# Dilated attention on one core: the scores of a block's three groups in one batch

**Profile.** The page is one execution under the profiler, slowest core; times in us unless marked ns, Lnnn a source line. Parts: engine busy times, 40 slices in busy tenths (PEclk is TensorE's granted clock), DMA queues, the critical chain, the costliest instruction groups (busy, mean ns, idle before and its releaser), DMA issues.

```text
span 2474.4 us, 33363 instructions
## 1 busy us (share of the span) xinstructions
PE 2397.1 (97%) x11866; PEld 1924.9 (78%) x11866; DVE 1696.9 (69%) x2479; ACT 1134.8 (46%) x2012; POOL 961.9 (39%) x768
## 2 busy tenths in 40 slices
PE   7999999999999998999899999999999999999997
PEld 6777777777678876777788888788778878887885
DVE  7455457676356775455778888768978888886655
ACT  6534254332146664324444444444654444445444
POOL 1111003342055872223456555333445555651211
PEclk9999999899999998999999999999999999999999
DMA  4332325444497426355223233497532232227764
GB/s 179 111 102 92 103 78 171 135 154 130 168 322 250 135 67 234 120 221 223 103 107 111 107 115 115 150 304 244 176 122 103 108 121 104 110 95 260 228 193 143
DMA packets 190116, 378.16 MB, mean 153 GB/s; under 512 B 17136, under 2 KB 61184, under 8 KB 180736
## 3 DMA queue, kind: packets, MB, share of 16 engines
q1 hardware_dynamic: 189952, 376.04, 44.7%
HBM read 252.00 MB, written 123.98 MB: 152 GB/s over the span
## 4 chain that ended last, share of the span: by engine, by line
PE 49%; DVE 7%; ACT 2%; issue 2%; DMA 1%; SPq 0%; POOL 0%; ACTq 0%; DVEq 0%; POOLq 0%
PE ff_bank L78 14%; PE ff_bank L80 14%; PE ff_bank L79 14%; PE op_bank L70 2%; PE op_bank L72 2%; PE op_bank L71 2%; DVE ff_y_gate L2947 2%; DVE ff_ring L2960 2%; DVE ff_ring L2908 1%; DVE ff_b_lo L2902 1%; ACT ff_y_gate L2748 1%; DMA op_mix_in<-mix_t 0%; ACT ff_ring L2763 0%; ACT ff_e L2725 0%; DVE ff_u L2929 0%
## 5 line engine op out<-in xcount | busy, mean ns | idle before, releaser
L79 PE MATMUL ff_bank<-ff_b_lo,ff_ring 128*128 128x512 f32 x1232 | 480.8, 390 | 0.0
L78 PE MATMUL ff_bank<-ff_b_hi,ff_ring 128*128 128x512 f32 x1056 | 416.7, 395 | 18.0 <-ACT ff_e L2725 11.6
L80 PE MATMUL ff_bank<-ff_b_hi,ff_ring 128*128 128x512 f32 x1056 | 412.7, 391 | 0.0
L70 PE MATMUL ip_bank<-ip_x_hi,ip_w_hi 128*128 128x512 f32 x736 | 307.2, 417 | 12.7 <-DVE ip_x_lo L721 12.7
L71 PE MATMUL ip_bank<-ip_x_lo,ip_w_hi 128*128 128x512 f32 x736 | 290.5, 395 | 0.0
L72 PE MATMUL ip_bank<-ip_x_hi,ip_w_lo 128*128 128x512 f32 x736 | 289.9, 394 | 0.0
L79 PEld LDWEIGHTS ff_bank<-ff_b_lo,ff_ring 128*128 128x128 f32 x1232 | 232.0, 188 | 47.5 <-issue 0.5
L78 PEld LDWEIGHTS ff_bank<-ff_b_hi,ff_ring 128*128 128x128 f32 x1056 | 199.0, 188 | 74.5 <-issue 29.0
L78 PE MATMUL ff_bank<-ff_ring,ff_ring 128*128 128x512 f32 x616 | 242.4, 394 | 6.0 <-DVE ff_ring L2960 6.0
L80 PE MATMUL ff_bank<-ff_ring,ff_ring 128*128 128x512 f32 x616 | 240.4, 390 | 0.0
L79 PE MATMUL ff_bank<-ff_ring,ff_ring 128*128 128x512 f32 x616 | 240.3, 390 | 0.0
(11 more groups left out here) (317 smaller groups left out, 4957.6 us busy)
## 6 DMA issues: line engine op xcount, KB each, us to landing
ff_raw<-in_slabs SPq DMA_DIRECT2D x44, 1024.0 KB, 4.8
proj_t<-ip_staged SPq DMA_DIRECT2D x92, 256.0 KB, 2.8
a_t<-ff_y_val SPq DMA_DIRECT2D x44, 512.0 KB, 2.6
t_t<-ff_t_sum SPq DMA_DIRECT2D x88, 256.0 KB, 2.0
ff_raw_ring<-t_t SPq DMA_DIRECT2D x56, 256.0 KB, 3.9
ff_raw_ring<-s_t SPq DMA_DIRECT2D x52, 256.0 KB, 3.3
rp_tables<-in_rope SPq DMA_DIRECT2D x24, 512.0 KB, 4.5
ff_raw_ring<-in_w_down SPq DMA_DIRECT2D x46, 256.0 KB, 3.5
```

What stands on the lines that cost most here:

```text
L70: pe.matmul(out, w_hi[k], x_hi[k], start=(k == 0), stop=False)
L78: pe.matmul(out, w_hi, x_hi, start=first, stop=False, skip_group_check=resumed)
L79: pe.matmul(out, w_hi, x_lo, start=False, stop=False, skip_group_check=resumed)
L80: return pe.matmul(out, w_lo, x_hi, start=False, stop=last, skip_group_check=resumed)
```

**Timings so far.**

| what | number |
|---|---|
| device time, median of three (lowest, highest) | 2469.27 us (2466.57, 2472.48) |
| span of the profiled execution, first to last instruction | 2474.4 us |
| mean granted TensorE clock over the span | 0.988 of full speed |
| busy over the span: PE, DVE, ACT, POOL | 97%, 69%, 46%, 39% |
| attention, dilation 1 (16 turns), 658 to 776 us: PE, DVE, ACT busy | 114.4, 65.3, 55.3 of 118 us |
| attention, double turns (8), 778 to 832 us: PE, DVE, ACT busy | 54.0, 33.3, 40.6 of 54 us |
| one turn in the steady state: dilation 1, double, dilation 4 | 7.61, 6.98, 7.12 us |
| one group's exponentials (ScalarE): dilation 1, double, dilation 4 | 0.84, 1.14, 0.91 us |

**Task.**

```python
SEQ = 2048; SWA_HEADS = 6; HEAD_DIM = 64; SWA_BLOCK = 128
DILATED_PATTERNS = ((128, 1), (512, 4), (2048, 16))
...
def banded_causal_attention(q, k, v, span):
    '''q,k,v [N,L,H,hd]: query m attends keys m-span..m (span <= SWA_BLOCK) via 128-query blocks
    with (previous, current) key blocks. Returns o [N,L,H,hd] f32 and log-sum-exp [N,L,H] f32.'''
    N, L, H, hd = q.shape
    nb = -(-L // SWA_BLOCK)
    Lp = nb * SWA_BLOCK
    pad = ((0, 0), (0, Lp - L), (0, 0), (0, 0))
    q, k, v = (jnp.pad(t, pad) for t in (q, k, v))
    qb = q.reshape(N, nb, SWA_BLOCK, H, hd)

    def with_prev(t):
        tb = t.reshape(N, nb, SWA_BLOCK, H, hd)
        prev = jnp.pad(tb, ((0, 0), (1, 0), (0, 0), (0, 0), (0, 0)))[:, :-1]
        return jnp.concatenate([prev, tb], axis=2)

    kb, vb = with_prev(k), with_prev(v)
    s = jnp.einsum('nbqhd,nbkhd->nbhqk', qb, kb).astype(jnp.float32) * (hd ** -0.5)
    qi = jnp.arange(SWA_BLOCK)[:, None]
    kj = jnp.arange(2 * SWA_BLOCK)[None, :]
    dist = qi + SWA_BLOCK - kj
    blk = jnp.arange(nb)[:, None, None]
    valid = (dist >= 0) & (dist <= span) & (blk * SWA_BLOCK + kj - SWA_BLOCK >= 0)
    s = jnp.where(valid[None, :, None], s, -jnp.inf)
    m = jnp.max(s, axis=-1, keepdims=True)
    p = jnp.exp(s - m)
    denom = jnp.sum(p, axis=-1, keepdims=True)
    o = jnp.einsum('nbhqk,nbkhd->nbqhd', p / denom, vb.astype(jnp.float32))
    lse = (m + jnp.log(denom))[..., 0].transpose(0, 1, 3, 2)
    return o.reshape(N, Lp, H, hd)[:, :L], lse.reshape(N, Lp, H)[:, :L]

def dilated_attention(q, k, v):
    '''Each head attends, for every (window, dilation) pattern, to positions t, t-d, t-2d, ... t-window;
    positions are gathered by stride (residue classes mod d), outputs combined with weights
    proportional to each pattern's softmax denominator. q,k,v [B,S,H,hd].'''
    B, S, H, hd = q.shape
    outs, lses = [], []
    for window, dil in DILATED_PATTERNS:
        L = S // dil

        def to_sub(t):
            return t.reshape(B, L, dil, H, hd).transpose(0, 2, 1, 3, 4).reshape(B * dil, L, H, hd)

        o, lse = banded_causal_attention(to_sub(q), to_sub(k), to_sub(v), window // dil)
        outs.append(o.reshape(B, dil, L, H, hd).transpose(0, 2, 1, 3, 4).reshape(B, S, H, hd))
        lses.append(lse.reshape(B, dil, L, H).transpose(0, 2, 1, 3).reshape(B, S, H))
    w = jax.nn.softmax(jnp.stack(lses, axis=0), axis=0)
    return jnp.einsum('pbsh,pbshd->bshd', w, jnp.stack(outs, axis=0))
...
def reference(x, norm_mix, w_in, ...):
    ...
        h = rms_norm(x, norm_mix[l])
        proj = h @ w_in[l]
    ...
        q = partial_rope(c_q.reshape(B, S, SWA_HEADS, HEAD_DIM), cos, sin)
        k = partial_rope(c_k.reshape(B, S, SWA_HEADS, HEAD_DIM), cos, sin)
        o_c = dilated_attention(q, k, c_v.reshape(B, S, SWA_HEADS, HEAD_DIM))
        o_c = rms_norm(o_c.astype(x.dtype).reshape(B, S, SWA_WIDTH), swa_norm[l])

        x = x + jnp.concatenate([o_a, o_b, o_c], axis=-1) @ w_out[l]
    ...
```

**Modification.** All three groups' scores of a block are made at the head of the turn, the masks of all three groups ahead of them (those of groups 0 and 1 in one product of 512 columns per head). Groups 0 and 1 lie side by side in one PSUM tile, group 2 in the other. The maxima of group 0 now wait until group 1's scores are done too; VectorE takes the maxima of groups 0 and 1 before it copies the turned probabilities of group 0; ScalarE has one order of exponentials for all stages; TensorE turns groups 0 and 1 over, then the values, and then the products begin. The batch waits for all of the last block's exponentials in the first 25 turns, for all of its maxima after that.

```diff
--- before.py
+++ after.py
@@ -1322,7 +1322,8 @@
             return 2 if double(j) else 1
 
         def scores_at(j, g):
-            return s_pair[(GROUPS * j + g) % 2][:, :, 0:2 * SPAN]
+            at = g % 2 * 2 * SPAN
+            return s_pair[g // 2][:, :, at:at + 2 * SPAN]
 
         def per_head(x):
             return x.rearrange("p c (h d) -> p c h d", d=OW)
@@ -1528,7 +1529,7 @@
         @block.scalar
         def _(act):
             def exps(j, g):
-                act.wait_ge(max_ready, GROUPS * j + (g + 1))
+                act.wait_ge(max_ready, GROUPS * j + (g + 1 if j >= FIRST_1 else max(2, g + 1)))
                 if j:
                     act.wait_ge(pt_done, GROUPS * j + (g - 2))
                 n = 2 * SPAN // parts(j)
@@ -1587,13 +1588,10 @@
             for j in range(TURNS + 5):
                 if j < TURNS:
                     exps(j, 0)
-                if j < FIRST_1:
-                    exps(j, 1)
                 if 0 <= j - 1 < TURNS:
                     turned_odd(j - 1)
-                if FIRST_1 <= j < TURNS:
+                if j < TURNS:
                     exps(j, 1)
-                if j < TURNS:
                     exps(j, 2)
                 if TILES_0 <= j - 1 < TURNS:
                     weights(j - 1)
@@ -1616,7 +1614,7 @@
             dve.memset(eps[:, :], EPS).then_inc(cleared, 1)
 
             def maxima(j, g):
-                dve.wait_ge(scores_ready, GROUPS * j + (g + 1))
+                dve.wait_ge(scores_ready, GROUPS * j + max(2, g + 1))
                 if g == 0 and 2 <= j < TILES_0 + 2:
                     dve.wait_ge(neg_saved, j - 1)
                 elif g == 0 and j >= 2:
@@ -1694,10 +1692,9 @@
             for j in range(TURNS + 4):
                 if j < TURNS:
                     maxima(j, 0)
+                    maxima(j, 1)
                 if 0 <= j - 1 < TURNS:
                     turned_even(j - 1, 0)
-                if j < TURNS:
-                    maxima(j, 1)
                 if FIRST_1 <= j - 2 < TURNS:
                     normalise(j - 2)
                 if j == TURNS + 1:
@@ -1729,39 +1726,43 @@
                     ins = pe.transpose(v_bank[:, g * SPAN:(g + 1) * SPAN], qkv[:, 2, g, b * SPAN:(b + 1) * SPAN], idf[:, :])
                 ins.then_inc(vt_done, 1)
 
-            def scores(j, g):
+            def scores(j):
+
                 pat, r, b = blocks[j]
-                if g == 0:
-                    if pat == 0:
-                        if b == 4:
-                            pe.wait_ge(qk_in[0], 32)
-                        if b and b % 4 == 0:
-                            pe.wait_ge(qk_in[b // 4], 32)
-                    else:
-                        pe.wait_ge(staged, staged_after(j))
-                        if double(j):
-                            pe.wait_ge(q_staged, j - TILES_0 + 1)
-                if GROUPS * j + g >= GROUPS * FIRST_1 + 2:
-                    pe.wait_ge(max_ready, GROUPS * j + g - 1)
-                elif GROUPS * j + g >= 2:
-                    pe.wait_ge(probs_ready, GROUPS * j + g - 1)
-                at = mask[:, 2 if double(j) else 1 if b else 0, :]
-                to = scores_at(j, g)
+                if pat == 0:
+                    if b == 4:
+                        pe.wait_ge(qk_in[0], 32)
+                    if b and b % 4 == 0:
+                        pe.wait_ge(qk_in[b // 4], 32)
+                else:
+                    pe.wait_ge(staged, staged_after(j))
+                    if double(j):
+                        pe.wait_ge(q_staged, j - TILES_0 + 1)
+                if j > FIRST_1:
+                    pe.wait_ge(max_ready, GROUPS * j)
+                elif j:
+                    pe.wait_ge(probs_ready, GROUPS * j)
                 if j < FIRST_1:
+                    at = mask[:, 2 if double(j) else 1 if b else 0, :]
                     for hh in range(2):
-                        pe.matmul(to[:, hh, :], idb[:, :], at, start=True, stop=False)
-                n = 2 * SPAN // parts(j)
-                for c in range(parts(j)):
+                        pe.matmul(s_pair[0][:, hh, :].rearrange("p (s k) -> p s k", s=2), idb[:, :], at.unsqueeze(1).to_broadcast([P, 2, 2 * SPAN]),
+                                  start=True, stop=True)
                     for hh in range(2):
-                        heads = slice(HD * hh, HD * (hh + 1))
-                        if pat == 0:
-                            q = (qk_first if b < 4 else qkv)[heads, 0, g, b * SPAN:(b + 1) * SPAN]
-                            k = (qk_first if b < 4 else qkv)[heads, 1, g, max(b - 1, 0) * SPAN:max(b + 1, 2) * SPAN]
-                        else:
-                            q = q_s[heads, j % 2, g, c * SPAN:(c + 1) * SPAN]
-                            k = k_s[heads, j % 2, g, n * c:n * (c + 1)]
-                        ins = pe.matmul(to[:, hh, n * c:n * (c + 1)], q, k, start=j >= FIRST_1, stop=c == parts(j) - 1)
-                ins.then_inc(scores_ready, 1)
+                        pe.matmul(scores_at(j, 2)[:, hh, :], idb[:, :], at, start=True, stop=True)
+                k_n = 2 * SPAN // parts(j)
+                for g in range(GROUPS):
+                    to = scores_at(j, g)
+                    for c in range(parts(j)):
+                        for hh in range(2):
+                            heads = slice(HD * hh, HD * (hh + 1))
+                            if pat == 0:
+                                q = (qk_first if b < 4 else qkv)[heads, 0, g, b * SPAN:(b + 1) * SPAN]
+                                k = (qk_first if b < 4 else qkv)[heads, 1, g, max(b - 1, 0) * SPAN:max(b + 1, 2) * SPAN]
+                            else:
+                                q = q_s[heads, j % 2, g, c * SPAN:(c + 1) * SPAN]
+                                k = k_s[heads, j % 2, g, k_n * c:k_n * (c + 1)]
+                            ins = pe.matmul(to[:, hh, k_n * c:k_n * (c + 1)], q, k, start=j >= FIRST_1, stop=True, skip_group_check=j < FIRST_1)
+                    ins.then_inc(scores_ready, 1)
 
             def turn_probs(i, g):
 
@@ -1812,21 +1813,16 @@
             for j in range(TURNS + 4):
                 now, last = j < TURNS, 0 <= j - 1 < TURNS
                 if now:
-                    scores(j, 0)
+                    scores(j)
                 if last:
                     turn_probs(j - 1, 0)
-                if now:
-                    scores(j, 1)
+                    turn_probs(j - 1, 1)
+                if j < TILES_0:
+                    turn_values(j)
                 if last:
-                    turn_probs(j - 1, 1)
                     sums(j - 1, 0)
                     turn_probs(j - 1, 2)
-                if now:
-                    scores(j, 2)
-                if last:
                     sums(j - 1, 1)
-                if j < TILES_0:
-                    turn_values(j)
                 if FIRST_1 <= j - 3 < TURNS:
                     turn_outputs(j - 3)
                 if last:
```

**Outcome.** Change in run time: +1.2%.

| | kernel before | changed kernel |
|---|---|---|
| device time, median (lowest to highest) of 4 runs | 2467.92 us (2466.45 to 2472.48) | 2496.36 us (2495.22 to 2504.59) |
| ratio to the kernel before | 1 | 1.0116, 95% interval 1.0096 to 1.0135 |
| span of the profiled execution | 2474.4 us | 2494.9 us |
| mean granted TensorE clock | 0.988 | 0.989 |
| one turn of dilation 1: the most frequent; the mean of the last 14 | 7.22; 7.38 us | 7.68; 7.68 us |

The kernel became slower by 28.4 us by the medians, forecast was +25 us (2494 us). The 7.61 us given above for a turn of dilation 1 before the change is one of the slower ones: from value transposes to value transposes 8 of the last 14 turns took 7.22 or 7.23 us, the other six 7.40 to 7.98 us.

What follows compares the result with a forecast made beforehand. TensorE bounds the attention before; the batch turns the engines into one chain. Dilation 4 adds 16 us, double turns 8, dilation 1 1.5, about 25 us in sum: 2494 us, range 2482 to 2506.

Steps and rivals of the forecast that it cites:

- TensorE's own saving: Attention: two of three entries to and exits from 64-row score products go, about 0.6 us per turn, 24 us over 40 turns.
- Its case of the whole saving won: Attention: loops shorter than added up, engines keep TensorE fed, 0.6 us per turn won: 2447 us; faster by over 0.2%: 0.07.
- The chain of dilation 4: Dilation 4: engines form one chain from the last block's end, 8.1 us against 7.12, +16 us in 16 turns.
- The double turns: Double turns: next batch waits for group 2's exponentials (1.14 us), 8.0 against 6.98 us, +8 us in eight turns.
- Dilation 1: Dilation 1: same loop with 0.84 us exponentials, 7.7 against 7.61 us per turn, +1.5 us.
- nothing behind the attention takes up the loss: After the attention: nothing overlaps it, so the sum, about 25 us, reaches the kernel's end.
- ScalarE has room: Attention: ScalarE, like GpSimd, was said to have room; no size given.

Runs made afterwards that it cites:

- all three edits: Changed kernel plus VectorE's copy between the maxima, late wait for group 2 and output scaling ahead of normalisation: 2479.41 us, ratio 1.0021 to the kernel before.

**Why the prediction was right.**

**The main cause.** With all scores at the head of the turn, TensorE, VectorE and ScalarE follow one another in a chain from the end of one block to the end of the next, and TensorE stands still in it. A double turn went from 6.98 to 8.08 us (8 turns), a turn of dilation 4 from 7.12 to 8.15 us (16 turns), and the 16 turns of dilation 1 took 1.1 us more in all (first to last value transposes 112.8 and 113.9 us): 8 x 1.10 + 16 x 1.03 + 1.1 = 26.4 us. From the first value transposes to the first product of the output projection the profiles have 300.9 us before (964.6 - 663.7) and 327.6 us after (987.0 - 659.4), 26.7 us more, beside 28.4 us between the medians (2467.92 and 2496.36 us, ratio 1.0116, 1.0096 to 1.0135). The two profiled spans differ by only 20.5 us, since that of the kernel before reached the attention 4.3 us later, ahead of anything that was changed (the granted clock was 0.52 in 476 to 490 us there, 1.00 in the changed kernel's profile), and took 1.9 us more behind it. Two edits that take away waits and leave the batch whole (group 2's exponentials waited for only ahead of group 2's masks; VectorE's output scaling ahead of its normalisation) brought the ratio to 1.0003 (0.9990 to 1.0015).

**TensorE's own saving was forecast at about 0.6 us per turn and is real, but only in part visible in a turn.** By the starts of the instructions the three score groups of a turn take 1.50 us in a row and 0.64 us each one by one, 0.42 us less; the mask products take 0.84 us for three times 0.31, 0.09 us less; and the transposes or products right behind scores take 0.05 to 0.11 us more than elsewhere, three times per turn before and once after. That is some 0.6 us in the first 24 turns, an estimate from these rows. The prediction's own figures (0.64 us per group, 0.43 of them streaming, two exits fewer) give 0.42 us, so its 0.6 contained a part for which it had no row. (Its case of the whole saving won, 2447 us, is not the 2469 before less 24 either; that is 2445.) In dilation 4 the waits say the same: 8.15 us less waits of 0.72 and 0.77 us are 6.66 us, 0.46 us below the 7.12 before. The Trainium skill, TensorEngine Tiling (Array Packing), section Key Properties, says that a change of tiling mode drains TensorE; the trace agrees in so far as one group and three groups fit 0.43 us each and 0.21 us once at the exit. TensorE's busy time fell by 19 us while the kernel grew slower, so the rival, that the batch costs TensorE time, is out. In the turn itself little of it arrives, even with all edits of the other engines' orders (the late wait for group 2, the early output scaling, VectorE's copy between the maxima, ScalarE's copy ahead of group 0's exponentials): 7.06 us in dilation 1, where most turns before took 7.22 and the mean was 7.38, and 7.07 against 7.12 us in dilation 4. Some 0.4 us per turn are still lost in short waits for copied probabilities. That kernel runs at 0.9976 of the time before (0.9963 to 0.9990).

**The chain of dilation 4 was forecast at 8.1 us and measured 8.15.** By its links: scores to first maxima 1.18 us (forecast 0.43 + 0.75), two groups' maxima 1.39 (1.40), copy to the transposes of group 2 1.68 (1.57 to 1.74), from there to the output transposes 2.22 (2.25), output transposes and last products 1.68 (1.68). The forecast's links add up to 8.25 us with 1.74 us for the third and to 8.08 with 1.57; the measured 8.15 lies between. Of the 1.03 us lost per turn 0.96 come back when the output scaling no longer stands behind the second copy: that alone took the ratio from 1.0116 to 1.0040 (1.0026 to 1.0053).

**The double turns were forecast at 8.0 us and measured 8.08.** From the batch to group 2's transposes it is 4.84 us (forecast 4.8), from those to the end of group 2's exponentials 3.11 (forecast 3.2), and the next batch starts 0.14 us later. Letting the masks of groups 0 and 1 go ahead of that wait took 0.50 us off a double turn and 0.43 us off a turn of dilation 1, and brought the ratio from 1.0116 to 1.0074 (1.0048 to 1.0099).

**Dilation 1 was forecast at 7.7 us and measured 7.68, but from a wrong starting value, and that its sum came out is in part luck.** The prediction set 7.7 against 7.61 us, +1.5 us for the stage. The turn of 7.61 us, read from 732.18 to 739.79 us, was one in which TensorE already waited: VectorE's copy of 6 maxima per partition took 1.04 us there and 0.16 us in the next turn, the copy of turned probabilities came late, and TensorE's weight load waited 0.37 us for it. Of the last 14 turns before 8 took 7.22 or 7.23 us, the mean is 7.38, so a turn lost 0.30 us on average, 14 x 0.30 = 4.2 us: TensorE's saving is outweighed by the new waits (0.36 to 0.45 us ahead of the batch, 0.21 us ahead of the products) instead of nearly cancelling them. The stage grew by only 1.1 us because its first turn fell from 9.43 to 6.29 us; what made that turn shorter stays open. The rows of the copy and of the wait, kernel before:

```profile
734.04 1.04 DVE L1660 COPY at_o_sb<-at_neg 128x6 f32<-128x6 f32 x1
...
736.52 0.97 PEld L1795 LDWEIGHTS at_o<-at_v_tok,at_probs_t 128*128 128x128 f32 x8 [0.37 <-DVE at_probs_t L1641]
...
741.65 0.16 DVE L1660 COPY at_o_sb<-at_neg 128x6 f32<-128x6 f32 x1
```

**That nothing behind the attention takes up the loss** held too: from the first product of the output projection to the end there are 1509.8 us before (2474.4 - 964.6) and 1507.9 us after (2494.9 - 987.0).

**What the prediction left out.** It said that ScalarE has room. By its busy time it has, but in the first 24 turns group 0's exponentials wait for group 1's maxima as well, and ScalarE's copy of turned probabilities is queued behind them. In the changed kernel that didn't matter, since VectorE made both maxima first anyway. With VectorE's copy put between the maxima it became the next link: TensorE waited 0.41 us (dilation 1) and 0.72 us (double) for ScalarE, and of some 10 us expected about 4 showed in the profile's attention, with a ratio of 1.0099 (1.0072 to 1.0126), not clear of the changed kernel's 1.0116. In the kernel with that copy moved, the late wait and the early output scaling, the turns were 7.48 and 7.82 us; with ScalarE's copy ahead of those exponentials as well they fell to 7.06 and 7.41 us. The program has this shared wait because of the layout, groups 0 and 1 side by side in the same PSUM banks. The Trainium skill, PSUM — Partial Sum Buffer, section PSUM bank collisions raise a hardware error, says that two engines must not be in one bank and the same partitions at once, whatever the columns; no run here tried it, all waits were kept.

**What stays open.** The double turns with every edit still take 7.41 us, 0.43 us more than before the change; waits of 0.24 us ahead of group 2's mask product and of 0.35 us ahead of the products are part of it. In the profiles the attention of that kernel takes 300.0 us (958.9 - 658.9), hardly less than the 300.9 before, so where its 0.24% come from is not settled by one profile each. Whether the batch could be had without the shared banks wasn't tried.

**What to carry to other kernels.**

Before pieces of work are gathered into a batch on the busiest engine, add up the chain through the other engines from one batch to the next: here TensorE saved some 0.5 us per turn of dilation 4 and then stood in waits of 1.49 us, although every other engine had been busy for less than 80% of that stage. Batch together with the orders of the other engines: give first what the batch or the products behind it wait for, and let independent parts of the batch (here the masks) go ahead of the wait. When a wait is removed, look for who is queued behind the same semaphore, since two edits that each help may not add. And take the turn before the change from all turns of a stage, not from one: 7.61 us stood for a stage whose turns mostly took 7.22.

**What the runs showed of the hardware that was not expected.**

TensorE's granted clock is below full in every profile where the attention begins and where it ends; in stretches of 8 us it reads down to 0.50, the lower of its two levels (1.2 of 2.4 GHz), as in 960 to 968 us before the change and 976 to 992 us after it, at the hand-over from one stage to the next. In five kernels short stretches below full clock also appear between 672 and 952 us. With the late wait for group 2, alone and together with the early output scaling, it is 0.67 and 0.76 in 696 to 704 us; one turn there took 11.60 and 11.44 us instead of 7.25, and 12 score products 2.93 instead of 1.57 us. Shortly before, TensorE had waited 1.55 and 1.43 us at once for VectorE. With VectorE's copy between the maxima it is 0.79 in 808 to 816 us, and a double turn there took 9.74 us (810.56 to 820.30) instead of 8.13, and 0.80 in 840 to 848 us; with all three edits 0.68 in 792 to 800 us, where double turns took 8.89 and 9.94 instead of 7.82 us. Those two had waits of 0.35 and 0.71 us in each turn before it. With ScalarE's copy moved as well it is 0.79 in 768 to 776 us, behind a wait of 2.30 us at the change of stages. In the kernel before, the changed kernel and the one with the early output scaling alone there is none between 672 and 952 us, although the changed kernel waits 0.52 and 0.76 us in each double turn, and a wait of 1.39 us in the kernel with ScalarE's copy moved (up to 686.94 us) was followed by none. So the length of the waits doesn't explain it, and one profile of each doesn't say how often it comes. The turns compared above are those at full clock.
